# The root of the layer norms: a logarithm and an exponential on ScalarE, or a square root on ScalarE and a reciprocal on VectorE

## The chip, the cores and the metric

One core of a Trainium2 chip. The metric is the device time of one launch in microseconds (us); lower is better. The engines are named as the profile names them: PE is TensorE (matmuls; PEld its weight loads), DVE is VectorE, ACT is ScalarE, POOL is GpSimd, SP is SyncE, which here issues the DMAs. Each engine works through its own list of instructions in order, and they wait for one another on semaphores.

## What is computed

One inference step of a trunk of 2 layers with shared weights, on 512 latent tokens and 128 context tokens, 1024 features each. A layer is a half feed-forward part, a block of four token mixers, and a second half feed-forward part. Each of the three ends in a residual sum and a layer norm over the features of a token, so there are six norms in all:

```
def layer_norm(x, g, b):
    xf = x.astype(F32)
    xc = xf - jnp.mean(xf, axis=-1, keepdims=True)
    var = jnp.mean(xc * xc, axis=-1, keepdims=True)
    return (xc * lax.rsqrt(var + EPS) * g.astype(F32) + b.astype(F32)).astype(x.dtype)
```

The part that this case is about is `lax.rsqrt(var + EPS)`: one number for each of the 640 tokens.

## The kernel before

The residual lies in SBUF with the features across the 128 partitions: X is 8 tiles (feature blocks m = 0 to 7) of 128 x 640 tokens, all float32. A sum over the features is therefore a matmul with a matrix of ones, whose result stands in every partition alike. That is why the variance of the 640 tokens, and its root, is a tile of 128 x 640 and not a row: RS (`rstd` in the profile).

The feed-forward parts split each operand of a matmul into a high and a low half (`h_hi` and `h_lo` for the activations, `w_split` for the weights; ACT makes the high half, DVE the low one) and multiply three products of them. The mixers take the activations unsplit (`h_mod`).

A norm runs over three engines, and the order on each is written out by hand, in one program per engine. I count the norms 0 to 5: sub 0, 1 and 2 of layer 0, then of layer 1.

- PE forms the sums for the mean's correction and for the variance, and stands still until the first tile of the next part is there.
- DVE subtracts the correction DELTA from two tiles of X at a time (`shift(i)`, L1896, 128 x 1280), writes the variance to RS (L1902), composes the modulation of the next part from small vectors (`mod_add`, `compose`), does one or two further subtractions, waits for the semaphore `rstd` (L1911), and multiplies the eight tiles of X by RS (L1920). In norms 0, 3 and 5 nothing is passed as `meanwhile` and it does `shift(1)` and `shift(2)` before that wait; in norms 1, 2 and 4 only `shift(1)`, while `shift(2)` and a split of weights (L1758, `weights_lo`) come between the multiplications, and the low halves of the tiles (`input_lo_tile`, L1763) too.
- ACT squares DELTA, waits for the variance (`v_ready`), and makes the root in RS in place: a logarithm with `eps` as its bias, then an exponential with the scale -0.5. `link` around the first makes ACT wait for its own instruction's end before it goes on; `finish` around the second raises `rstd` and waits for it. After that ACT modulates tile by tile, as DVE finishes them (`modulate`, or the affine step at the end of the program in norm 5).

All of ACT's instructions are issued through the helper `f`, so that they have one line in the profile, L1311. ACT evaluates its functions from tables; the compiler puts a load of a table (ACT_TABLE_LOAD) ahead of an instruction whose function the loaded table does not have.

Of the kernel before, what the change touches and what calls it, by code (L numbers as in the profile page):

```python
# [24 lines left out]
ACT = mybir.ActivationFunctionType  # L25
# [136 lines left out]
def norm_mods(l, sub):  # L162

    if sub < 2:
        return [((l, 8), (l, 9)), ((l, 13), (l, 15))][sub]
    return [(l + 1, 2), (l + 1, 3)] if l + 1 < DEPTH else []
# [35 lines left out]
def trunk_kernel(nc, a, consts, const_at):  # L202
    number, loaded_at, job, units = plan_layer()
    offsets, mod_at = per_layer(loaded_at, job), mod_order()
    with ExitStack() as ctx:
        def sb(name, cols, rows=P):
            return ctx.enter_context(nc.sbuf_tensor(name, [rows, cols], F32))
# [23 lines left out]
        RS = sb("rstd", TOK)  # L231
# [99 lines left out]
        def cc(name, rows=P):  # L331
            c0, n = const_at[name]
            return cst[0:rows, c0:c0 + n]
# [5 lines left out]
        eps = cc("eps")  # L339
# [40 lines left out]
        def chain(eng, signal):  # L380

            count = [0]

            def link(ins):
                count[0] += 1
                ins.then_inc(signal, 1)
                eng.wait_ge(signal, count[0])
            return link
# [6 lines left out]
        def bc(ap, shape):  # L395
            return ap.broadcast_to(shape)
# [912 lines left out]
        def _(act):  # L1309
            def f(out, in_, func=ACT.Copy, **kw):  # L1310
                return nc.scalar.activation(out, in_, func, **kw)  # L1311

            def mod_copy(l, i, bank):
                n = mod_at[l, i]
                act.wait_ge(mod_row, n + 1)
                if n >= 2:
                    act.wait_ge(mod_turned, n - 1)
                f(MROW[n % 2], banks[:, bank, (n % 2) * P:(n % 2 + 1) * P]).then_inc(mrow_copied, 1)
# [8 lines left out]
            link = chain(act, s["act_chain"])  # L1327
            for l in range(DEPTH):
                o = offsets[l]

                def finish(ins, name, value):

                    ins.then_inc(s[name], 1)
                    act.wait_ge(s[name], o[name] + value)
# [101 lines left out]
                def layer_norm(sub, meanwhile=None):  # L1436
                    mods = norm_mods(l, sub)
                    rows_bank = 1 if sub == 1 else 2
                    if mods:
                        if sub == 1:  # L1440
                            act.wait_ge(s["small_store"], o["small_store"] + 64)
                        mod_copy(*mods[0], rows_bank)
                    if meanwhile:
                        meanwhile()
                    act.wait_ge(s["delta_copied"], o["delta_copied"] + sub + 1)
                    act.wait_ge(s["sq_added"], o["sq_added"] + 7 * sub + 6)
                    f(DSQ, DELTA, ACT.Square).then_inc(s["dsq_ready"], 1)
                    act.wait_ge(s["v_ready"], o["v_ready"] + sub + 1)
                    link(f(RS[:], RS[:], ACT.Ln, bias=eps))
                    finish(f(RS[:], RS[:], ACT.Exp, scale=-0.5), "rstd", sub + 1)  # L1450
                    if mods:
                        mod_copy(*mods[1], rows_bank)

# [3 lines left out]
                ffn(0)  # L1457

                layer_norm(0)
                modulate(1)  # L1460

# [222 lines left out]
                for m in range(KT_M if l + 1 == DEPTH else 0):  # L1684
                    act.wait_ge(s["normed"], o["normed"] + 16 + m + 1)
                    f(X[:, m, :], X[:, m, :], ACT.Identity, scale=PTS1[l][:, R_LNG + 16 + m:R_LNG + 17 + m],
                      bias=PTS1[l][:, R_LNB + 16 + m:R_LNB + 17 + m]).then_inc(s["affine"], 1)
# [3 lines left out]
        def _(dve):  # L1691
            v = nc.vector
            link = chain(dve, s["dve_chain"])

            def mod_add(l, i, bank, first=0):

                n = mod_at[l, i]
                dve.wait_ge(mod_turned, n + 1)
                at = (n % 2) * P + first
                src = banks[:, bank, at:at + P].rearrange("p (m g) -> p m g", g=N_TURN)[:, :, 0:2]  # L1700
                sub, w, m0 = i // 6, i // 2 % 3, 4 * (i % 2)
                dst, bias = MODS[l][:, sub, w, m0:m0 + 4], bc(PTS1[l][:, 4 * i:4 * i + 4].unsqueeze(2), [P, 4, 2])
                if w == 1:
                    v.scalar_tensor_tensor(out=dst, in0=src, scalar=1.0, in1=bias, op0=ALU.add, op1=ALU.add).then_inc(mod_done, 1)
                elif w == 2 and sub != 1:
                    v.scalar_tensor_tensor(out=dst, in0=src, scalar=0.5, in1=bias, op0=ALU.mult, op1=ALU.add).then_inc(mod_done, 1)  # L1706
                else:
                    v.tensor_tensor(dst, src, bias, ALU.add).then_inc(mod_done, 1)
# [30 lines left out]
            for l in range(DEPTH):  # L1739
                o, MOD = offsets[l], MODS[l]  # L1740

                def finish(ins, name, value):
                    ins.then_inc(s[name], 1)
                    dve.wait_ge(s[name], o[name] + value)
# [15 lines left out]
                def input_lo_tile(n, m):  # L1760

                    dve.wait_ge(s["h_hi"], o["h_hi"] + 8 * n + m + 1)
                    v.tensor_tensor(HLO[:, m], GATE[:, m % 2], HHI[:, m].bitcast(F32), ALU.subtract).then_inc(s["h_lo"], 1)  # L1763
# [11 lines left out]
                def compose(sub, half):  # L1775

                    ln, sn = (l, sub + 1) if sub < 2 else (l + 1, 0)
                    ms = slice(4 * half, 4 * half + 4)
                    shift, scale = MODS[ln][:, sn, 0, ms], MODS[ln][:, sn, 1, ms]
                    dve.wait_ge(mod_done, max(mod_at[ln, 6 * sn + half], mod_at[ln, 6 * sn + 2 + half]) + 1)  # L1780
                    gain, bias = (bc(PTS1[l][:, r + 8 * sub + 4 * half:r + 8 * sub + 4 * half + 4].unsqueeze(2), [P, 4, 2]) for r in (R_LNG, R_LNB))
                    link(v.tensor_tensor(JOINT[:, 0, ms], scale, bias, ALU.mult))
                    v.tensor_tensor(JOINT[:, 1, ms], scale, gain, ALU.mult)
                    finish(v.tensor_tensor(JOINT[:, 0, ms], JOINT[:, 0, ms], shift, ALU.add), "composed", 2 * sub + half + 1)
# [102 lines left out]
                def layer_norm(sub, meanwhile=None):  # L1887
                    mods = norm_mods(l, sub)
                    dve.wait_ge(s["delta_ready"], o["delta_ready"] + sub + 1)
                    for b, t0, n in SEGS:  # L1890
                        ins = v.tensor_scalar(DELTA[:, t0:t0 + n], banks[:, 6 + b // 2, 0:n], 1.0 / D_MODEL, None, ALU.mult)
                    finish(ins, "delta_copied", sub + 1)

                    def shift(i):
                        x2 = X[:, 2 * i:2 * i + 2, :]
                        link(v.tensor_tensor(x2, x2, bc(DELTA.unsqueeze(1), [P, 2, TOK]), ALU.subtract))  # L1896

                    shift(0)
                    dve.wait_ge(s["var_ready"], o["var_ready"] + sub + 1)
                    dve.wait_ge(s["dsq_ready"], o["dsq_ready"] + sub + 1)  # L1900
                    for b, t0, n in SEGS:
                        ins = v.scalar_tensor_tensor(out=RS[:, t0:t0 + n], in0=banks[:, 4 + b // 2, 0:n], scalar=1.0 / D_MODEL,  # L1902
                                                     in1=DSQ[:, t0:t0 + n], op0=ALU.mult, op1=ALU.subtract)
                    ins.then_inc(s["v_ready"], 1)
                    if mods:
                        mod_add(*mods[0], 3)
                        compose(sub, 0)
                    shift(1)
                    if not meanwhile:
                        shift(2)  # L1910
                    dve.wait_ge(s["rstd"], o["rstd"] + sub + 1)  # L1911
                    for m in range(KT_M):
                        if m == 1 and mods:
                            mod_add(*mods[1], 3)
                            compose(sub, 1)
                        if m == 4 and meanwhile:
                            shift(2)
                        if m == 6:
                            shift(3)
                        v.tensor_tensor(X[:, m, :], X[:, m, :], RS[:], ALU.mult).then_inc(s["normed"], 1)  # L1920
                        if m == 1 and meanwhile:
                            meanwhile()
                        if m >= 2 and sub and mods:
                            input_lo_tile(sub, m - 2)
                    if sub == 1:
                        weights_lo(FFN_JOBS + 1)
                    if sub and mods:
                        input_lo_tile(sub, 6)
                        input_lo_tile(sub, 7)
# [34 lines left out]
                for d in range(2):  # L1964
                    cols = slice(N_DT + 4 * d, N_DT + 4 * d + 4)
                    bias = DTP[:, 4 * d:4 * d + 4]
# [336 lines left out]
```

## Time and profile before

| | |
|---|---|
| time, median of 3 runs | 3052.41 us (3051.79 to 3053.1) |
| the profiled execution | 3052.09 us |
| its span, first to last instruction | 3050.1 us |
| busy PE / DVE / ACT | 2916.8 (96%) / 1285.9 (42%) / 896.4 (29%) us |
| table loads on ACT | 64, 82.1 us |
| mean granted clock of PE | 0.983 of full speed |

The profile is one execution. The 1.99 us between its time and its span lie outside the first and the last instruction. A timeline lists instructions in order of their start, with runs of alike ones merged into one row (x3 for three); a bracket at its end gives how long the engine had been idle before, and what ended that. The granted clock is given as a share of the full 2.4 GHz.

### The profile page before, as it was taken

How to read it: one execution, taken by the hardware profiler on the slowest of the kernel's cores; microseconds unless marked ns; L12 is line 12 of the kernel's file. 1: busy time of each engine (PE TensorE's matmuls, PEld its weight loads, DVE VectorE, ACT ScalarE, POOL GpSimd, SP SyncE). 2: the span in 40 equal slices, each digit the busy share in tenths (PEclk: the TensorE clock that was granted, in tenths of full speed). 3: DMA queues.
4: the chain of work that ended last, by engine and by line, in shares of the span. 5: the costliest groups of instructions: out<-in, count | busy, mean ns of one | idle time of the engine just before them, and what ended most of it. 6: DMA issues, size and time to landing. Idle time of an engine off the chain costs nothing.

```text
span 3050.1 us, 46450 instructions
## 1 busy us (share of the span) xinstructions
PE 2916.8 (96%) x20109; PEld 2591.8 (85%) x20109; DVE 1285.9 (42%) x1850; ACT 896.4 (29%) x1254; POOL 32.3 (1%) x32
## 2 busy tenths in 40 slices
PE   6999999998999899999989999999999998999997
PEld 6999999676755699999989999977776657999997
DVE  3223225445764622322452322364366645233236
ACT  3222222323353422222242222233234514222223
POOL 0000000000000000000000000001000000000000
PEclk9999999999999999999999999999999999999998
DMA  8323334103220322322532232331141113213321
GB/s 295 87 62 84 83 110 138 49 21 101 80 90 14 111 70 64 85 78 72 171 113 77 67 83 78 116 109 55 28 137 57 64 28 111 69 58 88 83 57 54
DMA packets 359737, 259.02 MB, mean 85 GB/s; under 512 B 27232, under 2 KB 310180, under 8 KB 359460
## 3 DMA queue, kind: packets, MB, share of 16 engines
q1 hardware_dynamic: 359588, 256.85, 27.9%
q8 instruction: 116, 1.90, 0.3%
q14 instruction: 33, 0.27, 0.0%
HBM read 253.25 MB, written 3.57 MB: 84 GB/s over the span
## 4 chain that ended last, share of the span: by engine, by line
PE 90%; DVE 5%; ACT 1%; issue 1%; DMA 1%; SPq 1%; DVEq 0%; ACTq 0%
PE banks L751 57%; PE banks L661 17%; PE banks L608 1%; PE banks L1226 1%; PE banks L1052 1%; PE banks L880 1%; PE banks L1264 1%; PE banks L1247 1%; DMA w_slots<-in_ffn_w_gu 1%; PE banks L1219 1%; DVE x_res L1896 1%; DVE w_split L1758 1%; PE banks L946 1%; PE banks L931 1%; DVE x_res L1920 1%
## 5 line engine op out<-in xcount | busy, mean ns | idle before, releaser
L751 PE MATMUL banks<-h_hi,w_split 128*128 128x320 f32 x5312 | 1170.8, 309 | 2.1 <-DVE mod L1706 2.1
L751 PEld LDWEIGHTS banks<-h_hi,w_split 128*128 128x128 f32 x5312 | 888.7, 188 | 2.9 <-issue 2.9
L751 PE MATMUL banks<-h_lo,w_split 128*128 128x320 f32 x2656 | 820.7, 309 | 0.0
L751 PE MATMUL banks<-hid_hi,w_split 128*128 128x320 f32 x2816 | 624.0, 309 | 0.1
L1758 DVE TENSOR_TENSOR w_split<-w_slots,w_split 128x2048 fp32r<-128x2048 f32 x152 | 348.4, 2292 | 431.0 <-ACT w_split L1311 431.0
L1311 ACT ACTIVATE arena<-banks 128x640 f32<-128x640 f32 (+8 forms) x336 | 171.0, 537 | 1200.6 <-PE banks L751 886.5
L751 PEld LDWEIGHTS banks<-h_lo,w_split 128*128 128x128 f32 x2656 | 498.5, 188 | 0.0
L751 PEld LDWEIGHTS banks<-hid_hi,w_split 128*128 128x128 f32 x2816 | 471.7, 188 | 1.7 <-issue 1.2
L751 PE MATMUL banks<-hid_lo,w_split 128*128 128x320 f32 x1408 | 435.1, 309 | 0.0
L1311 ACT ACTIVATE w_split<-w_slots 128x2048 fp32r<-128x2048 f32 x152 | 290.2, 1909 | 413.2 <-PE banks L751 397.0
L1840 DVE TENSOR_TENSOR arena<-arena,banks 128x640 f32<-128x640 f32 x88 | 72.2, 821 | 748.5 <-ACT arena L1311 748.4
L661 PE MATMUL banks<-h_mod,w_slots 128*128 128x320 f32 (+1 forms) x1024 | 285.7, 438 | 0.7 <-PE banks L661 0.6
L661 PEld LDWEIGHTS banks<-h_mod,w_slots 128*128 128x128 f32 (+1 forms) x1024 | 193.4, 191 | 83.5 <-issue 5.3
L751 PEld LDWEIGHTS banks<-hid_lo,w_split 128*128 128x128 f32 x1408 | 264.3, 188 | 0.0
L661 PE MATMUL banks<-mixed,w_slots 128*128 128x128 f32 (+1 forms) x512 | 142.7, 440 | 1.7 <-DVE mixed L2222 1.1
L661 PEld LDWEIGHTS banks<-mixed,w_slots 128*128 128x128 f32 x512 | 78.9, 194 | 65.4 <-issue 63.8
L661 PE MATMUL banks<-w_slots,h_mod 128*128 128x256 f32 (+1 forms) x480 | 89.9, 346 | 0.0
L1311 ACT ACT_TABLE_LOAD x64 | 82.1, 1283 | 17.9 <-PE banks L661 14.2
L661 PEld LDWEIGHTS banks<-w_slots,h_mod 128*128 128x128 f32 x480 | 78.5, 191 | 8.7 <-issue 0.3
L769 PE MATMUL banks<-h_hi,w_split 128*128 128x320 f32 x160 | 54.9, 343 | 27.8 <-DVE h_lo L1763 27.8
L1311 ACT ACTIVATE arena<-arena 128x640 f32<-128x640 f32 (+3 forms) x85 | 63.2, 799 | 58.9 <-PE banks L1052 21.4
L1875 DVE SCALAR_TENSOR_TENSOR x_res<-banks,mod,x_res 128x320 f32<-128x320 f32 (+2 forms) x192 | 72.3, 432 | 17.7 <-PE banks L751 17.6
(265 smaller groups left out, 2386.1 us busy)
## 6 DMA issues: line engine op xcount, KB each, us to landing
w_slots<-in_ffn_w_gu SPq DMA_DIRECT2D x176, 512.0 KB, 5.2
arena<-in_w_mod SPq DMA_DIRECT2D x14, 2048.0 KB, 12.0
w_slots<-in_ffn_w_down SPq DMA_DIRECT2D x64, 384.0 KB, 3.6
w_slots<-in_ffn_w_down SPq DMA_DIRECT2D x64, 320.0 KB, 4.3
h_mod<-in_w_mod SPq DMA_DIRECT2D x8, 2048.0 KB, 8.0
w_slots<-in_w_mod SPq DMA_DIRECT2D x8, 2048.0 KB, 9.1
mixed<-in_w_mod SPq DMA_DIRECT2D x6, 2048.0 KB, 8.9
w_slots<-in_w_in SPq DMA_DIRECT2D x6, 2048.0 KB, 7.8
```

Source lines behind the costliest of these rows:

```text
L608: ins = mm(banks[N_TURN * q:N_TURN * (q + 1), bank, turned_cols(n)], SC[:, k, :], w[:, k, q, :], start=k == 0, stop=k == KT_M - 1, skip_gr ...
L661: ins = mm(out, lhs, rhs, start=i == 0, stop=i == len(pairs) - 1)
L751: ins = mm(banks[:, b0 + hf, 0:HALF], w[:, k, :], x[:, k, t], start=w is wlo and k == 0, stop=w is whi and x is hi and k == kt - 1, skip_g ...
L769: mm(out, wlo[:, g, k], HHI[:, k, t], start=k == 0, stop=False, skip_group_check=True)
L880: ins = mm(p_cols(f"x{ct}", b), w_zx[:, k, 256 + ct * P:256 + (ct + 1) * P], H[:, k, t0:t0 + n], start=k == 0, stop=k == KT_M - 1, skip_gr ...
L931: ins = mm(banks[:, 4 + c % 2, :], past[:, d], STEP[:, c % 2, d], start=d == 0, stop=d == 1)
L946: ins = mm(banks[:, 6 + c % 2, 256 + h * 64:320 + h * 64], SCORE[:, c % 2, d, h * P:(h + 1) * P], XDT[:, d, c, h * 64:(h + 1) * 64], start ...
L1052: ins = mm(banks[:, 2 * pair + h % 2, at:at + P], k[rows, h // 2, cols], q[rows, h // 2, cols], start=True, stop=True)
L1311: return nc.scalar.activation(out, in_, func, **kw)
L1758: v.tensor_tensor(WLO[n % 2], WRAW[n % 2], WHI[n % 2].bitcast(F32), ALU.subtract).then_inc(s["w_lo"], 1)
L1840: v.tensor_tensor(GATE[:, c].rearrange("p (h t) -> p h t", h=2), GATE[:, c].rearrange("p (h t) -> p h t", h=2), banks[:, 4 * par + 2:4 * p ...
L1875: ins = v.scalar_tensor_tensor(out=X[:, m, t0:t0 + cols], in0=src, scalar=MOD[:, sub, 2, m, grp:grp + 1], in1=X[:, m, t0:t0 + cols], op0=A ...
```

## The change

The logarithm becomes a square root, with the same `eps` as its bias, and carries the `finish` that raises `rstd`; the exponential goes. RS then holds the root and not its inverse, so DVE takes the reciprocal of RS in place, after it has waited for `rstd` and before the first multiplication. `link` makes DVE wait for the end of the reciprocal before it multiplies.

```
--- before.py
+++ after.py
@@ -1446,8 +1446,7 @@
                     act.wait_ge(s["sq_added"], o["sq_added"] + 7 * sub + 6)
                     f(DSQ, DELTA, ACT.Square).then_inc(s["dsq_ready"], 1)
                     act.wait_ge(s["v_ready"], o["v_ready"] + sub + 1)
-                    link(f(RS[:], RS[:], ACT.Ln, bias=eps))
-                    finish(f(RS[:], RS[:], ACT.Exp, scale=-0.5), "rstd", sub + 1)
+                    finish(f(RS[:], RS[:], ACT.Sqrt, bias=eps), "rstd", sub + 1)
                     if mods:
                         mod_copy(*mods[1], rows_bank)
 
@@ -1909,6 +1908,7 @@
                     if not meanwhile:
                         shift(2)
                     dve.wait_ge(s["rstd"], o["rstd"] + sub + 1)
+                    link(v.reciprocal(RS[:], RS[:]))
                     for m in range(KT_M):
                         if m == 1 and mods:
                             mod_add(*mods[1], 3)
```

On ACT the change stands at each of the six norms as it does at norm 0, here as one piece of the difference. `rstd` is RS, `cst` holds `eps`, `new_rows` takes a row of modulation values, and `h_mod<-x_res` is the first modulated tile.

```order
 L1311 ACT_TABLE_LOAD
 L1311 ACTIVATE rstd<-rstd,cst 128x640
-L1311 ACT_TABLE_LOAD
-L1311 ACTIVATE rstd<-rstd 128x640
 L1311 ACTIVATE new_rows<-banks 128x128
 L1311 ACTIVATE h_mod<-x_res,norm_mod 128x512
```

Of each norm's four instructions for the root two go, a table load among them; ahead of the square root one table load stays, and no load comes in elsewhere. On DVE, at norm 0, this stands in a row before the change:

```order
L1902 SCALAR_TENSOR_TENSOR rstd<-banks,h_mod 128x128
L1704 SCALAR_TENSOR_TENSOR mod<-banks,par_0 128x8
L1782 TENSOR_TENSOR norm_mod<-mod,par_0 128x8
L1783 TENSOR_TENSOR norm_mod<-mod,par_0 128x8
L1784 TENSOR_TENSOR norm_mod<-norm_mod,mod 128x8
L1896 TENSOR_TENSOR x_res<-x_res,mixed 128x1280 x2
L1920 TENSOR_TENSOR x_res<-x_res,rstd 128x640
```

and this after it (lines ahead of L1911 have moved up by one, as ACT's program is one line shorter):

```order
L1901 SCALAR_TENSOR_TENSOR rstd<-banks,h_mod 128x128
L1703 SCALAR_TENSOR_TENSOR mod<-banks,par_0 128x8
L1781 TENSOR_TENSOR norm_mod<-mod,par_0 128x8
L1782 TENSOR_TENSOR norm_mod<-mod,par_0 128x8
L1783 TENSOR_TENSOR norm_mod<-norm_mod,mod 128x8
L1895 TENSOR_TENSOR x_res<-x_res,mixed 128x1280 x2
L1911 RECIPROCAL rstd<-rstd 128x640
L1920 TENSOR_TENSOR x_res<-x_res,rstd 128x640
```

The reciprocal stands between DVE's subtractions and its first multiplication by the root, in every norm; nothing else on DVE, and nothing on PE, POOL or SP, changes its place.

## Rows read from the trace of the kernel before

**Rows 1.** Page, chain that ended last: shares of the span by engine.

```profile
PE 90%; DVE 5%; ACT 1%; issue 1%; DMA 1%; SPq 1%; DVEq 0%; ACTq 0%
```

**Rows 2.** Timeline, norm 0: start us, us, engine, line, operation, tiles [idle before <-releaser].

```profile
531.46 0.83 ACT L1311 ACTIVATE rstd<-rstd,cst 128x640 f32<-128x640 f32 x1 [0.41 <-DVE rstd L1902]
...
532.01 3.02 DVE L1896 TENSOR_TENSOR x_res<-x_res,mixed 128x1280 f32<-128x1280 f32 x2
532.30 1.28 ACT L1311 ACT_TABLE_LOAD   x1
533.60 0.74 ACT L1311 ACTIVATE rstd<-rstd 128x640 f32<-128x640 f32 x1
...
535.07 0.82 DVE L1920 TENSOR_TENSOR x_res<-x_res,rstd 128x640 f32<-128x640 f32 x1
...
537.35 11.07 PE L880 MATMUL banks<-h_mod,w_slots 128*128 128x320 f32 x32 [2.33 <-ACT h_mod L1311]
```

**Rows 3.** Groups by line and form, DVE, whole span: xcount | busy us, mean ns | idle before.

```profile
L1920 DVE TENSOR_TENSOR x_res<-x_res,rstd 128x640 f32<-128x640 f32 x48 | 38.1, 821 | 3.7 <-ACT rstd L1311 3.1
L1896 DVE TENSOR_TENSOR x_res<-x_res,mixed 128x1280 f32<-128x1280 f32 x24 | 35.7, 1489 | 0.5
...
L2206 DVE RECIPROCAL softmax_cols<-softmax_cols 128x1 f32<-128x1 f32 x80 | 12.8, 160 | 2.9 <-ACT arena L1311 1.5
...
L1975 DVE RECIPROCAL arena<-arena 128x40 f32<-128x40 f32 x2 | 0.8, 403 | 7.5 <-ACT arena L1311 7.5
...
L1733 DVE RECIPROCAL arena<-arena 128x4 f32<-128x4 f32 x1 | 0.2, 178 | 0.0
```

**Rows 4.** Timeline around norms 1, 2 and 4, of ACT, DVE and PE.

```profile
1038.30 0.83 ACT L1311 ACTIVATE rstd<-rstd,cst 128x640 f32<-128x640 f32 x1 [0.41 <-DVE rstd L1902]
...
1038.73 1.49 DVE L1896 TENSOR_TENSOR x_res<-x_res,mixed 128x1280 f32<-128x1280 f32 x1
1041.28 0.83 DVE L1920 TENSOR_TENSOR x_res<-x_res,rstd 128x640 f32<-128x640 f32 x1 [1.06 <-ACT rstd L1311]
...
1047.38 0.61 PE L769 MATMUL banks<-h_hi,w_split 128*128 128x320 f32 x1 [5.37 <-DVE h_lo L1763]
...
1061.16 0.42 PE L769 MATMUL banks<-h_hi,w_split 128*128 128x320 f32 x1 [0.91 <-DVE h_lo L1763]
...
1535.18 1.49 DVE L1896 TENSOR_TENSOR x_res<-x_res,mixed 128x1280 f32<-128x1280 f32 x1
1537.60 0.83 DVE L1920 TENSOR_TENSOR x_res<-x_res,rstd 128x640 f32<-128x640 f32 x1 [0.93 <-ACT rstd L1311]
...
1543.66 0.61 PE L769 MATMUL banks<-h_hi,w_split 128*128 128x320 f32 x1 [5.47 <-DVE h_lo L1763]
...
2537.15 1.49 DVE L1896 TENSOR_TENSOR x_res<-x_res,mixed 128x1280 f32<-128x1280 f32 x1
2539.71 0.83 DVE L1920 TENSOR_TENSOR x_res<-x_res,rstd 128x640 f32<-128x640 f32 x1 [1.06 <-ACT rstd L1311]
```

**Rows 5.** Timeline around norms 3 and 5, of DVE and ACT.

```profile
2030.27 3.02 DVE L1896 TENSOR_TENSOR x_res<-x_res,mixed 128x1280 f32<-128x1280 f32 x2
2033.32 0.83 DVE L1920 TENSOR_TENSOR x_res<-x_res,rstd 128x640 f32<-128x640 f32 x1
...
3029.55 3.01 DVE L1896 TENSOR_TENSOR x_res<-x_res,mixed 128x1280 f32<-128x1280 f32 x2
3032.65 4.50 DVE L1920 TENSOR_TENSOR x_res<-x_res,rstd 128x640 f32<-128x640 f32 x6
...
3031.81 0.74 ACT L1311 ACTIVATE rstd<-rstd 128x640 f32<-128x640 f32 x1
```

**Rows 6.** Busy us of each engine by stretch; then PEclk (granted), DMA share, GB/s.

```profile
540.00:542.00 2.00, 2.00 (x5) 1.25 (x4) 1.97 (x3) 2.00 (x5) 0.00 (x0) 0.54 0.00 0
...
1049.00:1051.00 2.00, 2.00 (x11) 2.00 (x10) 1.97 (x3) 1.97 (x4) 0.00 (x0) 0.65 1.06 368
...
1548.00:1550.00 2.00, 2.00 (x14) 2.00 (x13) 2.00 (x3) 1.87 (x4) 0.00 (x0) 0.81 0.01 5
```

More of the change, by code:

```diff
@@ L1448, in layer_norm @@
                     act.wait_ge(s["v_ready"], o["v_ready"] + sub + 1)
-                    link(f(RS[:], RS[:], ACT.Ln, bias=eps))
-                    finish(f(RS[:], RS[:], ACT.Exp, scale=-0.5), "rstd", sub + 1)
+                    finish(f(RS[:], RS[:], ACT.Sqrt, bias=eps), "rstd", sub + 1)
                     if mods:
@@ L1911, in layer_norm @@
                     dve.wait_ge(s["rstd"], o["rstd"] + sub + 1)
+                    link(v.reciprocal(RS[:], RS[:]))
                     for m in range(KT_M):
```

## The prediction

> **What bounds the kernel now.** I read the page first, for which engine the chain of waits follows [rows 1]: TensorE (PE) for 90% of the span, VectorE (DVE) for 5%, ScalarE (ACT) for 1%. So a norm matters where PE stands still for it. The second view is the timeline around the first of the six norms [rows 2], and there the reader should look for the engine that finishes last before the first multiplication by the root (L1920). ACT has the root ready at 533.60 + 0.74 = 534.34. DVE, which meanwhile subtracts the mean correction from the residual (L1896), is busy until 532.01 + 3.02 = 535.03, and its multiplication starts at 535.07. So ACT is 0.7 us early: DVE's subtractions set the time of this norm, not the logarithm and the exponential. PE resumes only at 537.35, on the tile that comes of that multiplication. The third view is the same timeline around the other norms [rows 4, 5], because the code differs: three norms do two subtractions before the root is wanted (norms 0, 3 and 5, counted through both layers), and three do one (norms 1, 2 and 4).
>
> **What the change removes.** Per norm, on ACT: one table load of 1.28 us, one exponential of 0.74 us, and the hand-over between them. Together it is the time from the end of the logarithm, 531.46 + 0.83 = 532.29, to 534.34: 2.05 us [rows 2]. Six norms make 12.3 us of ACT. The square root takes the logarithm's place; no square root is in this trace. I give it the logarithm's 0.83 us, the row of the same shape and the same bias operand. What that is worth is not 12.3 us: DVE stood idle for the root for 3.1 us in all 48 multiplications together [rows 3], and this is all that a faster root can give back. It lies in norms 1, 2 and 4 at 1.06, 0.93 and 1.06 us [rows 4] and is next to nothing in norm 5, where both engines end within 0.01 us (3029.55 + 3.01 and 3031.81 + 0.74, [rows 5]).
>
> **What it adds.** Per norm, on DVE, one reciprocal of 128x640, between the wait for the root and the first multiplication. Nothing stands beside it: the subtractions are through, the eight multiplications of DVE's queue stand behind it, ACT's modulation stands behind those, and PE behind that. Its price comes from the three reciprocals that the trace has [rows 3]: 178 ns for 4 elements per partition, 403 ns for 40, 160 ns for 1. From 4 to 40 elements it grows by 225 ns over 36, which is 6.25 ns for each; what is left is 178 - 4 x 6.25 = 153 ns, and by that line 1 element would be 159 ns against 160 seen. So 640 elements: 153 + 640 x 6.25 = 4153 ns, call it R = 4.15 us. The nearest row from below is DVE's multiplication of the same 128x640 at 821 ns; it is far off, since that one grows by (1489 - 821) / 640 = 1.04 ns per element [rows 3] and the reciprocals visibly do not. I take 4.15, because three points of the very operation lie on one line, and keep 0.82 as the other end. A price below nothing is excluded: it is one more instruction in DVE's queue. The row of 40 elements as a whole, 403 / 40 = 10.1 ns per element, would make 6.45 us; that takes the fixed part for a price per element, and is the end from above.
>
> **The sum, norm by norm.** The new start of the first multiplication is the later of two things, the end of DVE's subtractions and the end of the square root, plus 0.03 us of hand-over (2030.27 + 3.02 = 2033.29 to 2033.32 in norm 3, [rows 5]), plus R, plus 0.03 us again.
> - Norms 0 and 3 [rows 2, 5]: the root is ready at 532.29, DVE is free at 535.03, so nothing of the 2.05 us is gained and all of R is paid. The reciprocal starts where the multiplication starts now, at 535.07, and that comes R + 0.03 = 4.18 us later. Norm 3 is alike (DVE free at 2033.29): +4.18.
> - Norm 5 [rows 5]: free at 3032.56, so 3036.77 against 3032.65: +4.12.
> - Norm 1 [rows 4]: the logarithm, now the square root, ends at 1038.30 + 0.83 = 1039.13; DVE is free at 1038.73 + 1.49 = 1040.22. So 1040.25 + 4.15 + 0.03 = 1044.43 against 1041.28: +3.15.
> - Norm 4 likewise: 2537.15 + 1.49 = 2538.64, then 2542.85 against 2539.71: +3.14.
> - Norm 2 likewise: 1535.18 + 1.49 = 1536.67, then 1540.88 against 1537.60: +3.28.
>
> Together 22.05 us, or 6 R - 2.85 for any other R. A slower square root changes little: it has 1.09 us to spare in norm 1 and 2.7 us in norm 0.
>
> **Does the delay reach the end?** In norms 1 and 4 PE later stands still again for DVE's low halves (L1763), for 0.91 us before the last tile [rows 4], so DVE sets the pace to the end of the norm and a later DVE is a later PE. In norm 0 PE resumes on the first modulated tile and then works without a break [rows 2]; in norm 2 it resumes on the first low half [rows 4] and is not stopped again in that norm. In norm 5 the multiplications, ACT's affine step, the transposes and the copies out follow one another to the end of the program. I count all six delays in full.
>
> **The clock.** PE stands still long enough in each norm for the granted clock to fall to 0.5, 1.2 GHz, and it comes back some time after PE resumes. When, a row's mean tells: 0.65 over 1049 to 1051 is 1.4 us at half and 0.6 at full, so the clock is back at 1050.4 [rows 6], 3.0 us after PE resumed at 1047.38 in norm 1 [rows 4]. In norm 0 it is back at 541.8, 4.5 us after 537.35 [rows 2, 6], and in norm 2 at 1548.8, 5.1 us after 1543.66 [rows 4, 6]. A stop that is 3 to 4 us longer starts from a clock that has already fallen, so I count no change. But where within these 3.0 to 5.1 us each norm falls may shift; at half speed 2.1 us are worth about 1 us, in the norms where PE has nothing to wait for afterwards. For norms 0, 2 and 3 together that is 3 us either way.
>
> The profiled execution took 3052.09 us, its span 3050.1 and 2.0 around it, which is 0.3 under the median of 3052.41 and inside the runs shown. 3052.09 + 22.05 = 3074.1 us, slower by 0.72%. About 0.2%, 6.1 us, is what a measurement of this kernel can tell from no change.
>
> **The rivals.**
> - *The reciprocal costs what an ordinary DVE operation of its size costs* (no slower than before). Place: the same six gaps; price R = 0.82. Then 6 x 0.82 - 2.85 = +2.1 us, 3054.2, no change that can be measured. For it: no row has a reciprocal of more than 40 elements, so a fixed part that I took for a slope can't be ruled out there. Against it: the three rows on one line [rows 3]. It decides from R = 1.5 us, that is 2.1 ns per element, downwards.
> - *The reciprocal takes longer than the line.* Place: again the same gaps; price: 10.1 ns per element, R = 6.45, so 6 x 6.45 - 2.85 = +35.9 us, 3088.0. For it: an extrapolation by 16 times, in which a long instruction may have costs that a short one hasn't. Against it: from 4 to 40 elements each one cost 6.25 ns, not 10.1.
> - *The three norms ahead of the feed-forward parts hide their delay* behind weights that they wait for anyway, and only norms 0, 3 and 5 pay: 2 x 4.18 + 4.12 = +12.5 us, 3064.6. For it: in norms 1, 2 and 4 transfers and splits of weights run at the same time. Against it: the wait of PE there ends on DVE's low halves, not on a transfer [rows 4].
> - *Faster by more than 0.2%* would need 6.1 us, and the idle time that a quicker root can fill is 3.1 us [rows 3]; even R = 0 gives only -2.85 us, 3049.2.
>
> **Chances.** The forecast 0.85, the dear reciprocal 0.05, the hidden norms 0.04, the cheap reciprocal 0.05, a gain that I don't see 0.01. The first three are slower by over 0.2%: 0.94; the cheap reciprocal is the same: 0.05; faster: 0.01. The forecast's own range is 22 us, give or take 3 for the clock and 1 to 2 for the line's slope and the hand-overs: 3069 to 3079. It leaves out less than 2 in 10 and stands as the range.
>
> **What the changed profile would show.** A reciprocal on the tile of the root, six times, close to 4.15 us each; twelve fewer instructions on ACT in all, six of them table loads, and some 12 us less of its busy time; DVE's busy time up by 25 us; no idle time of DVE before the reciprocal in any norm, as the root is there first; the first multiplication of each norm 3.1 to 4.2 us later behind the end of DVE's variance (L1902) than now; and PE's pauses at the norms longer by the same. The prediction falls if the reciprocal is near 1 us, if DVE waits for the square root, or if PE's pause grows by less than DVE's.

## The result, and the profile after

The change made the kernel slower: 3074.73 us (3073.54 to 3077.74, four runs) against 3052.1 (3051.63 to 3053.1, four runs), a ratio of 1.0077 with a 95% interval of 1.0065 to 1.0089, so slower by about 0.8%. The forecast was 3074.1.

The page of the changed kernel, part 1 and the chain that ended last:

```profile
PE 2915.3 (95%) x20109; PEld 2591.5 (84%) x20109; DVE 1310.3 (43%) x1856; ACT 883.9 (29%) x1242; POOL 32.3 (1%) x32
...
PE 89%; DVE 6%; ACT 1%; issue 1%; DMA 1%; SPq 1%; DVEq 0%; ACTq 0%
```

Against the table and [rows 1] of before, ACT is busy for 896.4 - 883.9 = 12.5 us less and DVE for 1310.3 - 1285.9 = 24.4 us more. The profiled execution took 3073.54 us, with a span of 3070.7, 20.6 us above that of before. The chain has passed from PE to DVE by one point of each.

The groups of DVE by line and form (mean ns after the comma, then the idle time before them and what ended most of it) show what was added:

```profile
L1920 DVE TENSOR_TENSOR x_res<-x_res,rstd 128x640 f32<-128x640 f32 x48 | 38.1, 821 | 0.7
...
L1911 DVE RECIPROCAL rstd<-rstd 128x640 f32<-128x640 f32 x6 | 24.9, 4153 | 0.2
```

The reciprocal takes 4153 ns for 640 elements, and DVE no longer idles for the root: in [rows 3] the multiplications had 3.1 us of waits on ACT, here the 0.7 us of idle time that is left before them has no releaser named. ACT's own groups:

```profile
L1311 ACT ACT_TABLE_LOAD x58 | 74.4, 1283 | 17.8 <-PE banks L661 14.2 <-POOL cond L2242 1.2
...
L1311 ACT ACTIVATE rstd<-rstd,cst 128x640 f32<-128x640 f32 x6 | 5.0, 828 | 2.5 <-DVE rstd L1901 2.5
```

There are 58 table loads instead of 64, and the square root takes 828 ns, as the logarithm did. Norm 0 in the timeline, first the row of ACT, then those of DVE, then those of PE (they answer to [rows 2]; each engine's rows are in order of time):

```profile
531.19 0.83 ACT L1311 ACTIVATE rstd<-rstd,cst 128x640 f32<-128x640 f32 x1 [0.41 <-DVE rstd L1901]
...
530.27 0.89 DVE L1901 SCALAR_TENSOR_TENSOR rstd<-banks,h_mod 128x512 f32<-128x512 f32 x2
...
531.74 3.02 DVE L1895 TENSOR_TENSOR x_res<-x_res,mixed 128x1280 f32<-128x1280 f32 x2
534.79 4.15 DVE L1911 RECIPROCAL rstd<-rstd 128x640 f32<-128x640 f32 x1
538.98 0.82 DVE L1920 TENSOR_TENSOR x_res<-x_res,rstd 128x640 f32<-128x640 f32 x1
...
532.38 0.33 PE L618 MATMUL banks<-cst,new_rows 128*128 128x128 f32 x1 [1.60 <-ACT new_rows L1311]
541.27 19.23 PE L880 MATMUL banks<-h_mod,w_slots 128*128 128x320 f32 x64 [8.56 <-ACT h_mod L1311]
```

The root is ready at 531.19 + 0.83 = 532.02 and lies there until 534.79, since DVE is still subtracting until 534.76. Then the reciprocal holds DVE until 538.94, and the first multiplication starts 538.98 - 530.27 = 8.71 us after the variance (L1901), where it was 535.07 - 530.53 = 4.54. PE resumes at 541.27, after 8.56 us in which it had nothing to do. The kernel before had one small matmul inside this stop (L618, which transposes a row of modulation values):

```profile
534.70 0.33 PE L618 MATMUL banks<-cst,new_rows 128*128 128x128 f32 x1 [3.65 <-ACT new_rows L1311]
```

It cut the stop into 3.65 and 2.33 us. Now it runs about 2 us earlier after the variance, because ACT is done with the root earlier, and so the stop has pieces of 1.60 and 8.56 us: PE resumes 11.00 us after the variance, where it was 537.35 - 530.53 = 6.82. Norm 1, which answers to [rows 4], in the same order:

```profile
1041.45 0.83 ACT L1311 ACTIVATE rstd<-rstd,cst 128x640 f32<-128x640 f32 x1 [0.41 <-DVE rstd L1901]
...
1040.53 0.89 DVE L1901 SCALAR_TENSOR_TENSOR rstd<-banks,h_mod 128x512 f32<-128x512 f32 x2
...
1041.87 1.49 DVE L1895 TENSOR_TENSOR x_res<-x_res,mixed 128x1280 f32<-128x1280 f32 x1
1043.40 4.15 DVE L1911 RECIPROCAL rstd<-rstd 128x640 f32<-128x640 f32 x1
1047.58 0.82 DVE L1920 TENSOR_TENSOR x_res<-x_res,rstd 128x640 f32<-128x640 f32 x1
...
1053.64 0.61 PE L769 MATMUL banks<-h_hi,w_split 128*128 128x320 f32 x1 [10.67 <-DVE h_lo L1762]
...
1067.42 0.41 PE L769 MATMUL banks<-h_hi,w_split 128*128 128x320 f32 x1 [0.92 <-DVE h_lo L1762]
```

Here the square root is through at 1042.28 and DVE at 1043.36, so that the 1.06 us of idle time is gone, and the reciprocal takes its place and 3.15 us more: 1047.58 - 1040.53 = 7.05 against 3.90.

### The profile page after: what moved, and what is told of

Same layout as the page of the kernel before. It is cut to its first block, busy times and chain, and to the rows that moved or that the text cites. A ratio compares the mean times of both kernels' runs of the same rounds, so it can differ in the third digit from the quotient of the medians.

```text
span 3070.7 us, 46444 instructions
## 1 busy us (share of the span) xinstructions
PE 2915.3 (95%) x20109; PEld 2591.5 (84%) x20109; DVE 1310.3 (43%) x1856; ACT 883.9 (29%) x1242; POOL 32.3 (1%) x32
## 4 chain that ended last, share of the span: by engine, by line
PE 89%; DVE 6%; ACT 1%; issue 1%; DMA 1%; SPq 1%; DVEq 0%; ACTq 0%
PE banks L751 57%; PE banks L661 17%; PE banks L608 1%; PE banks L1226 1%; PE banks L1052 1%; PE banks L880 1%; PE banks L1264 1%; PE banks L1247 1%; DMA w_slots<-in_ffn_w_gu 1%; DVE x_res L1895 1%; DVE rstd L1911 1%; PE banks L1219 1%; DVE w_split L1757 1%; PE banks L946 1%; PE banks L931 1%
```

## The experiments

Each row of this table has, for one kernel, the stretch from the start of DVE's variance to its first multiplication by the root in the six norms (from the timeline of its profile), the sum of the six against that of the kernel before, and the measured difference of the medians (each against the kernel before on the same chip).

| kernel | norm 0 | 1 | 2 | 3 | 4 | 5 | sum, against before | measured |
|---|---|---|---|---|---|---|---|---|
| before | 4.54 | 3.90 | 3.90 | 4.53 | 3.91 | 3.90 | | |
| after | 8.71 | 7.05 | 7.19 | 8.72 | 7.05 | 8.03 | +22.1 | +22.6 |
| reciprocal added to before | 8.71 | 8.09 | 8.08 | 8.71 | 8.08 | 8.09 | +25.1 | +23.7 |
| half a reciprocal | 6.71 | 5.06 | 5.18 | 6.71 | 5.06 | 6.04 | +10.1 | +9.2 |
| three reciprocals | 17.09 | 15.44 | 15.56 | 17.10 | 15.43 | 16.41 | +72.4 | +74.1 |
| reciprocal, late subtractions | 6.03 | 7.07 | 7.19 | 6.03 | 7.06 | 8.03 | +16.7 | +18.6 |
| one ACT instruction | 4.52 | 2.87 | 3.00 | 4.53 | 2.87 | 3.84 | -3.1 | -3.4 |
| one ACT instruction, late subtractions | 1.85 | 2.87 | 3.00 | 1.85 | 2.87 | 3.85 | -8.4 | -8.4 |
| before, late subtractions | 3.90 | 3.90 | 3.90 | 3.90 | 3.90 | 3.90 | -1.3 | -0.4 |

The theory was that of the prediction: DVE's queue sets the time of a norm, a faster root is worth only the time that DVE idles for it, and the reciprocal is paid in full. The rivals were that ACT's saving is on the path, that part of the delay is hidden, and that the reciprocal's price does not go by the element.

**The DVE half alone.** The kernel before, with the logarithm and the exponential, and a reciprocal that nobody reads:

```
                     dve.wait_ge(s["rstd"], o["rstd"] + sub + 1)
+                    link(v.reciprocal(DSQ, RS[:]))
                     for m in range(KT_M):
```

> The kernel before, with one reciprocal of 128x640 more on VectorE at the place where the change has it, from the inverse root into a scratch tile that nothing reads; the logarithm and the exponential stay. Theory (VectorE's queue sets the norms, nothing hides the reciprocal): each of the six norms pays 4.15 us plus 0.03 of hand-over, none gets anything back, so +25.1 us, 3077.2, ratio 1.0082; VectorE still idles about 1.06, 0.93 and 1.06 us for the root in norms 1, 2 and 4. Rival (part of the delay is hidden behind weights in norms 1, 2 and 4): +12.5 us, 3064.6, ratio 1.0041.

Measured: 3075.53 us, ratio 1.0078 (1.0062 to 1.0093, which holds the expected 1.0082). DVE in norm 1, from the timeline:

```profile
1041.82 1.49 DVE L1896 TENSOR_TENSOR x_res<-x_res,mixed 128x1280 f32<-128x1280 f32 x1
1044.38 4.15 DVE L1912 RECIPROCAL h_mod<-rstd 128x640 f32<-128x640 f32 x1 [1.06 <-ACT rstd L1311]
1048.56 0.82 DVE L1921 TENSOR_TENSOR x_res<-x_res,rstd 128x640 f32<-128x640 f32 x1
```

The idle time for the root, 1.06 us, is there as in [rows 4], and the reciprocal follows it. Against the changed kernel, norm 1 is 1.04 us dearer and norm 0 is the same, as it should be if ACT's saving is worth something only where DVE idles. The rival that hides norms 1, 2 and 4 falls: the first multiplications come 4.2 us later there too, and its ratio of 1.0041 lies outside the interval of the times.

**The reciprocal's size.** The changed kernel with the reciprocal on half of the columns (the tokens of the other half get no inverse; the scale keeps the numbers in range):

```
-                    finish(f(RS[:], RS[:], ACT.Sqrt, bias=eps), "rstd", sub + 1)
+                    finish(f(RS[:], RS[:], ACT.Sqrt, scale=1e-3, bias=eps), "rstd", sub + 1)
...
-                    link(v.reciprocal(RS[:], RS[:]))
+                    link(v.reciprocal(RS[:, 0:HALF], RS[:, 0:HALF]))
```

> The changed kernel with the reciprocal on the first 320 of the 640 columns only, and a scale of 0.001 in the square root that keeps the numbers in range; the other 320 tokens are multiplied by the root and not by its inverse, so that part of the computation is changed. Theory (6.25 ns per element on a fixed 153 ns, 6 R - 2.85): R = 2.15 us, +10.1 us, 3062.2, ratio 1.0033. Rival (a fixed price of the instruction, or a price that only long tiles have): R stays near 4.15, +22 us, 3074, or falls to some 0.5 us, no change.

Measured: 3061.04 us, ratio 1.0031 (1.002 to 1.0042, with the expected 1.0033 inside). Its group:

```profile
L1911 DVE RECIPROCAL rstd<-rstd 128x320 f32<-128x320 f32 x6 | 12.9, 2153 | 0.2
```

153 + 320 x 6.25 = 2153 ns, to the nanosecond. With 1, 4, 40, 320 and 640 elements, one line runs through all five sizes to within 1 ns.

**Three reciprocals in a row.**

```
                     link(v.reciprocal(RS[:], RS[:]))
+                    link(v.reciprocal(RS[:], RS[:]))
+                    link(v.reciprocal(RS[:], RS[:]))
```

> The changed kernel with three reciprocals in a row in place of one, each waiting for the one ahead; the result is the same. Theory (all that VectorE is late reaches the end, and the longer stop of TensorE costs nothing more in clock): 2 x 4.18 = 8.36 us more in each norm, 50.2 in all, on top of 22.05: +72.2 us, 3124.1, ratio 1.0237. Rival (something behind the norms absorbs a part, or a longer stop is paid by a clock that comes back later): less than +66 or more than +78 us; in the profile the stretch from a norm's first multiplication to the next norm would change by more than 0.5 us a norm.

Measured: 3125.51 us, ratio 1.0246 (1.023 to 1.0262). DVE in norm 0:

```profile
535.04 4.15 DVE L1911 RECIPROCAL rstd<-rstd 128x640 f32<-128x640 f32 x1
539.23 4.15 DVE L1912 RECIPROCAL rstd<-rstd 128x640 f32<-128x640 f32 x1
543.41 4.15 DVE L1913 RECIPROCAL rstd<-rstd 128x640 f32<-128x640 f32 x1
547.60 0.82 DVE L1922 TENSOR_TENSOR x_res<-x_res,rstd 128x640 f32<-128x640 f32 x1
```

Each one starts 0.03 to 0.04 us after the end of the one ahead, and the six norms grow by 72.4 us in all; the span grew by 72.0 (3122.1 against 3050.1) and the median by 74.1, with an interval that holds both numbers. Twelve microseconds of DVE a norm reach the end as fully as four do. The expectation named a sign for its rival, a stretch from a norm's first multiplication to the next norm's variance that changes by more than 0.5 us. Against the changed kernel three of the five do: +0.99 behind norm 0, +0.89 behind norm 3 and -1.13 behind norm 4. They don't speak for the rival. Against the kernel before, the first two are +0.23 and +0.31, and the third is as short in the run with the shortest stops (487.86 us here, 487.83 with one ACT instruction and late subtractions). Nor does the clock come back later after the longer stop: the granted clock is 0.84 over 554 to 556 and 0.69 over 2086 to 2088, which, worked as in the prediction, puts its return 4.8 and 2.8 us after PE resumed at 549.89 and 2084.43.

**The ACT half alone.** ACT also has a function that gives the inverse of the square root at once, so that there is one instruction and no reciprocal:

```
-                    link(f(RS[:], RS[:], ACT.Ln, bias=eps))
-                    finish(f(RS[:], RS[:], ACT.Exp, scale=-0.5), "rstd", sub + 1)
+                    finish(f(RS[:], RS[:], ACT.Abs_reciprocal_sqrt, bias=eps), "rstd", sub + 1)
```

> The ScalarE half of the change without the VectorE half: the function that gives the inverse of the square root in one ScalarE instruction, so that one table load and one instruction of every norm go and no reciprocal comes. Theory (VectorE sets the norms; only its idle time for the root comes back): -1.03, -0.90 and -1.03 us in norms 1, 2 and 4, -0.06 in norm 5, nothing in norms 0 and 3, together about -3 us, 3049.1, ratio 0.9990; table loads 58 instead of 64. Rival (ScalarE's time is all on the path): 6 x 2.05 = -12.3 us, 3039.8, ratio 0.9960.

Measured: 3048.53 us, ratio 0.9989 (0.998 to 0.9998). ACT and DVE in norm 1:

```profile
1038.99 1.28 ACT L1311 ACT_TABLE_LOAD   x1
1040.68 0.83 ACT L1311 ACTIVATE rstd<-rstd,cst 128x640 f32<-128x640 f32 x1 [0.41 <-DVE rstd L1901]
...
1039.76 0.89 DVE L1901 SCALAR_TENSOR_TENSOR rstd<-banks,h_mod 128x512 f32<-128x512 f32 x2
...
1041.11 1.49 DVE L1895 TENSOR_TENSOR x_res<-x_res,mixed 128x1280 f32<-128x1280 f32 x1
1042.63 0.82 DVE L1919 TENSOR_TENSOR x_res<-x_res,rstd 128x640 f32<-128x640 f32 x1
```

The root is ready at 1040.68 + 0.83 = 1041.51, DVE is through at 1042.60 and goes straight on; the first multiplication comes 2.87 us after the variance, against 3.90. In norm 0 the table shows 4.52 against 4.54: ACT's 2 us are worth nothing there. So 12.3 us less of ACT give 3.1 us in the table, and the rival of -12.3 us falls: its ratio of 0.9960 lies outside the interval.

**The order of DVE's work.** If DVE's two subtractions are what holds up norms 0 and 3, they can be moved behind the first multiplications. The edit is the same in three kernels:

```
-                    shift(1)
-                    if not meanwhile:
+                    if sub:
+                        shift(1)
+                    if sub and not meanwhile:
                         shift(2)
...
-                        if m == 4 and meanwhile:
+                        if m == 2 and not sub:
+                            shift(1)
+                        if m == 4 and (meanwhile or not sub):
                             shift(2)
```

With one ACT instruction:

> As the run with one ScalarE instruction, and in norms 0 and 3 the two further subtractions of the mean's correction come between VectorE's multiplications (ahead of tiles 2 and 4) and not ahead of the wait for the root. Theory (in these norms VectorE's two subtractions of 3.02 us were the last thing ahead of the first multiplication, and TensorE works more slowly through the tiles than VectorE brings them): the first multiplication and TensorE's resumption come 2.7 us earlier in norms 0 and 3, so -5.5 us more than the run with one ScalarE instruction: about -8.5 us, 3043.6, ratio 0.9972. Rival (the work is only moved, and TensorE waits for the later tiles instead): as the run with one ScalarE instruction, ratio 0.9990.

Measured: 3043.52 us, ratio 0.9974 (0.9963 to 0.9984), faster than both kernels of this case. Norm 0, of ACT, DVE and PE:

```profile
531.48 0.83 ACT L1311 ACTIVATE rstd<-rstd,cst 128x640 f32<-128x640 f32 x1 [0.41 <-DVE rstd L1901]
...
530.56 0.89 DVE L1901 SCALAR_TENSOR_TENSOR rstd<-banks,h_mod 128x512 f32<-128x512 f32 x2
...
532.41 0.82 DVE L1922 TENSOR_TENSOR x_res<-x_res,rstd 128x640 f32<-128x640 f32 x1 [0.41 <-ACT rstd L1311]
533.82 0.83 DVE L1922 TENSOR_TENSOR x_res<-x_res,rstd 128x640 f32<-128x640 f32 x1
534.57 1.48 DVE L1895 TENSOR_TENSOR x_res<-x_res,mixed 128x1280 f32<-128x1280 f32 x1
...
534.70 20.12 PE L880 MATMUL banks<-h_mod,w_slots 128*128 128x320 f32 x64 [1.69 <-ACT h_mod L1311]
```

The first multiplication waits for ACT now (0.41 us), it starts at 532.41, 1.85 us after the variance, and PE resumes at 534.70, 4.14 us after the variance against 6.82 before. The work that was moved holds nobody up: PE goes through its 64 matmuls without a wait for a later tile. They take 20.12 us, where the run with one ACT instruction alone, whose subtractions stand ahead, has 19.39. These are that run's row of PE, its granted clock, and the granted clock of the run with late subtractions:

```profile
540.28 19.39 PE L880 MATMUL banks<-h_mod,w_slots 128*128 128x320 f32 x64 [4.37 <-ACT h_mod L1311]
```

```profile
544.00:546.00 2.00, 2.00 (x8) 1.35 (x7) 1.97 (x3) 2.00 (x5) 0.00 (x0) 0.96 0.00 0
```

```profile
540.00:542.00 2.00, 2.00 (x8) 1.33 (x7) 2.00 (x2) 2.00 (x4) 0.00 (x0) 0.99 0.00 0
```

The clock, at half from PE's resumption on in both, is back at 544.16 in the one, 3.9 us after PE resumed, and at 540.04 in the other, 5.3 us after: 1.5 us more at half speed are worth 0.7 us, and that is the difference. In norm 3 the late subtractions have the shorter time, 19.05 against 19.41. The rival (the work is only moved) falls by the times too: its ratio of 0.9990 lies outside the interval.

With the changed kernel:

> The changed kernel with the two further subtractions of norms 0 and 3 moved between the multiplications (ahead of tiles 2 and 4). Theory: the reciprocal of these norms starts when the square root is there, at the place of 532.32 instead of 535.07, and ends 2.75 us earlier; norms 1, 2, 4 and 5 stay as in the changed kernel: 22.05 - 5.5 = +16.6 us, 3068.6, ratio 1.0054. So the order of VectorE's work is worth a quarter of the change's price, and the reciprocal itself the rest. Rival (the moved subtractions hold up the later tiles): ratio 1.007.

Measured: 3069.98 us, ratio 1.0065 (1.0049 to 1.008). DVE in norm 0:

```profile
532.61 0.89 DVE L1901 SCALAR_TENSOR_TENSOR rstd<-banks,h_mod 128x512 f32<-128x512 f32 x2
...
534.46 4.15 DVE L1912 RECIPROCAL rstd<-rstd 128x640 f32<-128x640 f32 x1 [0.41 <-ACT rstd L1311]
538.64 0.83 DVE L1923 TENSOR_TENSOR x_res<-x_res,rstd 128x640 f32<-128x640 f32 x1
```

The reciprocal starts 1.85 us after the variance and the first multiplication 6.03 us after it, 2.68 us sooner than in the changed kernel. In the table the norms cost 16.7 us, as expected; the median is 2 us above that, and its interval, 1.0049 to 1.008, holds both the expected 1.0054 and the rival's 1.007. The timeline bears out that DVE starts sooner; whether the rival takes some of it back, the times don't decide.

With the kernel before:

> The kernel before (logarithm and exponential) with the two further subtractions of norms 0 and 3 moved between the multiplications. Theory: the first multiplication there now waits for ScalarE, which has the root 0.7 us before VectorE is through today, so 0.65 us earlier in each of the two norms, together -1.3 us, 3050.6, ratio 0.9996; VectorE shows an idle time of some 2.3 us ahead of its first multiplication in norms 0 and 3. Rival (the order alone was the gain of the run with one ScalarE instruction and late subtractions): -5.5 us, ratio 0.998.

Measured: 3050.97 us, ratio 0.9999 (0.9989 to 1.0008). ACT and DVE in norm 0:

```profile
533.14 0.74 ACT L1311 ACTIVATE rstd<-rstd 128x640 f32<-128x640 f32 x1
...
530.08 0.89 DVE L1902 SCALAR_TENSOR_TENSOR rstd<-banks,h_mod 128x512 f32<-128x512 f32 x2
...
533.98 0.82 DVE L1923 TENSOR_TENSOR x_res<-x_res,rstd 128x640 f32<-128x640 f32 x1 [2.46 <-ACT rstd L1311]
```

DVE now idles 2.46 us for the exponential, and its first multiplication comes 3.90 us after the variance instead of 4.54: the expected 0.64 us in each of two norms, too little for the times to tell. The rival, that the order alone was the gain, falls: its ratio of 0.998 lies outside the interval. The pair of edits is worth more than its parts: late subtractions alone 1.3 us in the table, one ACT instruction alone 3.1, both together 8.4. In norms 0 and 3 each one alone leaves the other engine as the last to finish.

## Why the prediction was right, step by step

- *Who sets a norm.* DVE, as said: the root was early in every norm after the change, and taking away ACT's two instructions without adding anything to DVE gave 3.1 us of the 12.3.
- *The price of the reciprocal.* 4.153 us forecast and measured. The extrapolation by 16 times from 40 elements held: 320 and 640 elements lie on the line of the three small sizes. The multiplication of the same shape, 821 ns, taken as its price, would have been wrong by a factor of 5. The half-size run excludes a fixed price.
- *The sum.* Norm by norm the forecast was 4.18, 3.15, 3.28, 4.18, 3.14 and 4.12, and the timeline has 4.17, 3.15, 3.29, 4.19, 3.14 and 4.13, together 22.07 against 22.05.
- *Does it reach the end?* Yes. In norms 1, 2 and 4, where a rival hid the delay, PE resumes 3.11, 3.28 and 3.10 us later after the variance than before. The runs with a larger delay (a reciprocal added to the kernel before, three reciprocals) and the one with a smaller (half a reciprocal) go by the same sum. In norm 1 PE waited for the last tile's low half as before (0.92 us, norm 1 above).
- *The clock.* I counted nothing, with 3 us either way. In the profile the stretches from the first multiplication of norms 0 and 3 to the next norm's variance gave 0.76 and 0.58 us back. These are the rows by stretch in which the granted clock returns after them (PEclk stands ahead of the DMA share and GB/s):

```profile
544.00:546.00 2.00, 2.00 (x7) 1.41 (x6) 1.97 (x3) 2.00 (x5) 0.00 (x0) 0.79 0.00 0
...
2052.00:2054.00 2.00, 2.00 (x6) 1.25 (x6) 1.97 (x3) 2.00 (x5) 0.00 (x0) 0.62 0.00 0
```

Worked as in the prediction, 0.79 over 544 to 546 puts the return at 544.84, 3.6 us after PE resumed at 541.27, where it was 4.5 us; 0.62 over 2052 to 2054 puts it at 2053.5, 4.0 us after PE resumed in norm 3 at 2049.47. At half speed the first is worth 0.9 / 2 = 0.45 us, and PE's first 64 matmuls of the mixers bear it out: these are PE in norm 0 of the kernel before, over the whole of that work,

```profile
537.35 19.68 PE L880 MATMUL banks<-h_mod,w_slots 128*128 128x320 f32 x64 [2.33 <-ACT h_mod L1311]
```

19.68 us, where the row of the changed kernel above has 19.23 for the same 64: 0.45 less. The profiled span is 20.6 us longer, not 22.1, and a part of the difference lies there. It is an effect of where the return happens to fall, 2.8 to 5.7 us after PE resumed behind norms 0 and 3 in the profiles of this case, and not a gain of the change: the median of four runs is 22.6 us up, and the runs scatter over 4 us.
- *The total* came out at 3074.73 for a forecast of 3074.1, and the rest of 0.6 us is within that scatter. That the term of the clock, open by 3 us, took so little of it is luck; that the six gaps grew as they did is not.

The estimate of 8 cycles per element is refuted: five sizes of reciprocal measure 6.25 ns per element. The Trainium skill (VectorE: DVE Perf Modes, "Walkthrough: the 8-slice pipeline in each mode") speaks of a repeat count of 8, and I had taken each repeat for one cycle per element. At the 0.96 GHz that the Trainium skill gives for VectorE (Trainium Architecture — The Big Picture, "The five engines, in one table"), the measured price is an estimated 6 cycles. What the count of 8 stands for, no run here shows. The sum that I gave for that estimate was also a little off: 6 x 5.5 - 2.85 is 30.15, just above 30 and not below.

## What to carry to other kernels

Where two engines work side by side up to one meeting point, look first at which of them arrives last: a saving on the other one is worth at most the wait that the profile shows there, here 3.1 of 12.3 us, and work that is added to the late one is paid in full. Price an operation by its own kind at other sizes, two points give the slope, and not by another operation of the same shape; a reciprocal on VectorE costs 6.0 times the multiplication's 1.04 ns per element here. Once the shorter root was in place without a reciprocal, the next gain was in the order of the other engine's work: in the table together the two edits brought 8.4 us, apart 3.1 and 1.3.

## What was not expected of the hardware

- The logarithm and the exponential loaded a table each, in every norm: in [rows 2] a load of 1.28 us stands between them. The Trainium skill (ScalarE: Activation LUTs, "Table sets: the hidden batching unit") has a set that holds both and counts one load for such a pair; in this program it was two, and the measurement decides. With the `eps` tile as its bias the logarithm takes 828 ns, the square root 828 and the inverse root 827; the exponential, which has no bias tile, takes 737, and the square of DELTA, which has none either, 738. The Trainium skill (ScalarE: Activation LUTs, "Step-by-step: what each stage is for") has the rule that all functions cost the same per element, and these rows agree with it.
- The time ahead of norm 0, which no edit touches, differs from run to run. DVE's variance of norm 0 starts at 530.53 before and 530.27 after, but at 533.48 in the run with one ACT instruction and at 532.61 in the one with the reciprocal and late subtractions. One piece of it is 64 matmuls with the condition at the start, PE in the kernel before and in the run with one ACT instruction:

```profile
25.12 1.95 PE L608 MATMUL banks<-arena,cond 128*32 128x128 f32 x64 [1.84 <-DMA arena<-in_w_mod]
```

```profile
25.16 3.52 PE L608 MATMUL banks<-arena,cond 128*32 128x128 f32 x64 [2.36 <-DMA arena<-in_w_mod]
```

1.95 against 3.52 us for the same work. The granted clock is what differs, as the rows over 26 to 28 show, first of the kernel before, then of the other:

```profile
26.00:28.00 2.00, 1.64 (x42) 1.09 (x34) 0.17 (x1) 0.28 (x1) 0.00 (x0) 1.00 1.16 294
```

```profile
26.00:28.00 2.00, 2.00 (x44) 1.99 (x40) 0.00 (x0) 0.00 (x0) 0.00 (x0) 0.50 1.14 291
```

Full speed in the one, half in the other, where PE had stood idle for the DMA for 2.36 us ahead of these matmuls instead of 1.84. It makes 1.57 of the 2.95 us by which that run's norm 0 starts later; the cause of the rest stays open. So a single profile can't weigh 3 us by its span; the stretches around the norms could be read to 0.03 us, and the six of them summed.
